# Two transformer blocks in sequence: seven quarter products in place of eight in the up and gate projections

**Profile.** One profiled execution on the slowest core, in us unless ns is written; L12 is line 12 of the kernel. 1 busy time (PEld: TensorE's weight loads), 2 busy tenths in 40 slices (PEclk: granted clock), 3 DMA queues, 4 the chain that ended last, 5 costly groups with the idle time before them and its releaser, 6 DMA issues.

```text
span 2419.9 us, 28651 instructions
## 1 busy us (share of the span) xinstructions
PE 2386.0 (99%) x11134; PEld 1944.4 (80%) x11134; DVE 1448.5 (60%) x1994; ACT 873.7 (36%) x1230; POOL 22.7 (1%) x39
## 2 busy tenths in 40 slices
PE   8999999999999999999999999999999999999998
PEld 7887888888887887888887786888888777888886
DVE  6997646444446846444446725565566776665566
ACT  4455445222223834322223625422122465222122
POOL 0000000000000000000000000000000000000000
PEclk9999999999999999999999999999999999999999
DMA  5222312322222211222222220233333211222221
GB/s 183 105 101 92 122 35 105 114 104 88 103 88 103 77 64 70 105 97 94 97 94 102 77 105 35 83 109 118 120 112 120 87 53 64 93 96 95 104 90 66
DMA packets 38811, 228.06 MB, mean 94 GB/s; under 512 B 8837, under 2 KB 8917, under 8 KB 12496
## 3 DMA queue, kind: packets, MB, share of 16 engines
q1 hardware_dynamic: 31680, 219.17, 25.3%
q0 software_dynamic: 7056, 7.86, 1.3%
HBM read 221.71 MB, written 5.24 MB: 94 GB/s over the span
## 4 chain that ended last, share of the span: by engine, by line
PE 86%; DVE 7%; ACT 5%; issue 1%; DMA 1%; SPq 0%; DVEq 0%; ACTq 0%
PE bank L710 85%; DVE w_lo L2074 2%; ACT w_hi L1483 1%; DMA w_raw<-weights_in 1%; ACT xs L1564 1%; ACT xh L1502 1%; DVE xl L2089 1%; DVE cacc L2310 1%; PE bank L1414 1%; DVE xs L2204 0%; DVE xs L2184 0%; ACT pr L1806 0%; DVE sum_x L2096 0%; DVE sum_q L2103 0%; DVE xs L2160 0%
## 5 line engine op out<-in xcount | busy, mean ns | idle before, releaser
L2074 DVE TENSOR_TENSOR w_lo<-w_raw,w_hi 128x2048 fp32r<-128x2048 f32 x200 | 458.2, 2291 | 372.7 <-ACT w_hi L1483 372.6
L710 PE MATMUL bank<-xh,w_hi 128*128 128x512 f32 x1408 | 553.6, 393 | 13.3 <-DVE w_lo L2532 6.7
L710 PE MATMUL bank<-xl,w_hi 128*128 128x512 f32 x1408 | 548.9, 390 | 0.0
L710 PE MATMUL bank<-xh,w_lo 128*128 128x512 f32 x1408 | 548.8, 390 | 0.0
L1483 ACT ACTIVATE w_hi<-w_raw 128x2048 fp32r<-128x2048 f32 x200 | 381.6, 1908 | 400.1 <-PE bank L710 394.1
L2160 DVE TENSOR_TENSOR xs<-xs,bank 128x512 f32<-128x512 f32 x448 | 294.5, 684 | 102.1 <-PE bank L710 101.1
L710 PEld LDWEIGHTS bank<-xh,w_hi 128*128 128x128 f32 x1408 | 264.8, 188 | 77.2 <-DVE w_lo L2532 6.7
L710 PEld LDWEIGHTS bank<-xh,w_lo 128*128 128x128 f32 x1408 | 264.8, 188 | 55.4
L710 PEld LDWEIGHTS bank<-xl,w_hi 128*128 128x128 f32 x1408 | 265.0, 188 | 54.3 <-issue 0.5
L710 PE MATMUL bank<-yh,w_hi 128*128 128x512 f32 x576 | 227.2, 394 | 0.4 <-DVE w_lo L2074 0.3
L710 PE MATMUL bank<-yl,w_hi 128*128 128x512 f32 x576 | 224.3, 389 | 0.0
(11 more groups left out here) (299 smaller groups left out, 2868.3 us busy)
## 6 DMA issues: line engine op xcount, KB each, us to landing
w_raw<-weights_in SPq DMA_DIRECT2D x204, 1024.0 KB, 4.8
rel_scratch<-vt POOLq DMA_DIRECT2D x8, 384.0 KB, 19.9
bias<-rel_scratch POOLq DMA_DIRECT2D x8, 256.0 KB, 3.2
y_out<-xs SPq DMA_DIRECT2D x8, 256.0 KB, 2.2
xs<-x_in SPq DMA_DIRECT2D x3, 512.0 KB, 8.7
mk<-mem_in POOLq DMA_DIRECT2D x1, 1024.0 KB, 7.3
window<-consts_in POOLq DMA_DIRECT2D x1, 576.0 KB, 6.4
xs<-x_in SPq DMA_DIRECT2D x2, 256.0 KB, 4.5
```

The source lines that it names most:

```text
L710: return pe.matmul(dst, a, b, start=start, stop=stop)
L2074: dve.tensor_tensor(w_lo[:, slot(c), :], w_raw[:, c % 2, :], w_hi[:, slot(c), :].bitcast(F32), ALU.subtract)\
```

**Timings so far.**

- median of 3 runs: 2421.45 us (2421.07 to 2422.88)
- profiled execution: span from first to last instruction: 2419.9 us; its time outside the span isn't recorded
- PE busy: 2386.0 us, 99%
- DVE busy: 1448.5 us, 60%
- ACT busy: 873.7 us, 36%
- mean granted TensorE clock: 0.999

**Computes.**

```python
for l in range(2):                                   # first block
    y = hybrid_ab_mixer(x, ...) if l == 0 else multiscale_pool_mixer(x, ...)
    x = layer_norm(ALPHA * x + y, ...)
    y = memory_cross_attention(x, mem_n, ...)        # 256 memory tokens
    x = layer_norm(ALPHA * x + y, ...)
    y = (silu(x @ ffn_wg[l]) * (x @ ffn_wu[l])) @ ffn_wd[l]          # width 2816
    x = layer_norm(ALPHA * x + y, ...)
for l in range(2):                                   # second block
    h = h + (gla_mixer if l == 0 else swa_mixer)(rmsnorm(h), ...)
    u = relu(rmsnorm(h, ln_mlp[l]) @ w_up[l])                        # width 4096
    h = h + (u * u) @ w_down[l]
return rmsnorm(h, ln_final)
```

**Change tried.** Up and gate units, but for the first of each kind in a stage, are computed by a scheme of Strassen's kind (Winograd's form). Inputs (1024), outputs (256) and tokens (512) are each halved; in place of the eight quarter products of 4 input tiles x 128 outputs x 256 tokens there are seven, some of them of sums of weight quarters and sums of token quarters. `SEVEN` numbers the units concerned: 20 in each gated stage, 14 in each plain one.

- **PE** (`seven`): seven products of 4 tiles x 3 matmuls of 256 tokens, in six fills `P1, Q1, P2, R, Q2, P3` of three banks: P in bank 0 or 1, Q in bank 2, R in bank 3. P2, P3 and Q2 accumulate on what the bank holds, so each waits until ACT has copied the value before it.
- **Weight sums** (`quad_sums`, DVE): three sums per unit into `ext` and one in place in `w_raw`, 512 elements each; their high and low parts go to `hix` and `lox`. The unit's split is cut into four pieces on ACT (`quads_hi`) and DVE (`quads_lo`): 1024, 1024, 1024 and 512 elements.
- **Token sums** (`combined_sums`, `combined_hi`, `combined_lo`): four sums of token quarters per stage, 128 x 1024 each, made once at the start of the stage. In the plain stages they are made from `xs` and the norm's gain, tile by tile.
- **Draining**: ACT copies P1, Q1, P2 and R (256 columns each) to `rb` (`partial`); DVE adds them to Q2 and P3 (`tile_sum`), in each case into one tile of 128 x 512. Silu, the product and the relu then work in SBUF.
- **MLPs**: DVE makes max(u, 0) * rstd; ACT squares it twice, once rounded into `mhh` and once in place.
- **Order**: a loop step is now up, down, gate (gated) or down, up (plain), with the down unit's split in halves; two units of a plain stage and two of a gated one run ahead of the first seven-product unit.
- **POOL**: the token sums of the gated stages lie over `memh`, `meml`, `mk` and `mv`. Memory's parts are stored to DRAM when they are made and loaded again behind ffn0's last seven-product unit, with the `window` constants behind them. The bias tables are loaded when mlp0's last seven-product unit is used.

The core of the diff (the plan of banks, the packing of the weights in quarters and the declarations left out):

```diff
@@ PE
+                def seven(tag, which, c, i=None, first=False):
...
+                    def product(f, dst, w_, x_, start=False):
+                        for k in range(4):
+                            a = slice(k * P, (k + 1) * P)
+                            last = mm3(dst, (w_[0][:, a], w_[1][:, a]), x_(k), start and k == 0, k == 3, shared=True)
+                        if f:
+                            full(last, (name, tag, which, f))
...
+                    at_piece(1)
+                    free_bank("P1")
+                    product("P1", p_[:, 0:MEM], of_unit(0), quarter(0, 0), start=True)
+                    free_bank("Q1")
+                    product(None, q_[:, 0:MEM], of_unit(1), quarter(1, 0), start=True)
+                    at_piece(2)
...
+                    product("Q1", q_[:, MEM:], of_sums(0), combined(0))
...
+                    free_bank("P2")
+                    product("P2", p_[:, 0:MEM], of_sums(1), combined(1))
+                    at_piece(3)
+                    free_bank("R")
+                    product("R", r_[:, 0:MEM], of_unit(3), combined(2), start=True)
+                    pe.wait_ge(w_lo_ready, at(i, per, c + 1))
+                    free_bank("Q2")
+                    product("Q2", q_[:, MEM:], of_sums(2), quarter(1, 1))
+                    free_bank("P3")
+                    product("P3", p_[:, 0:MEM], of_unit(2), combined(3))
...
+                def gated_step(tag, c, i=None):
+                    seven(tag, "u", up_unit(name, c), i)
+                    down(tag, down_unit(name, c - 1), c - 1, i)
+                    seven(tag, "g", gate_unit(name, c + 1), i)
+
+                def plain_step(tag, c, i=None, first=False):
+                    down(tag, down_unit(name, c), c, i)
+                    seven(tag, "u", up_unit(name, c + 2), i, first)
...
+                    up("p0", "u", U, ready)
+                    up("p1", "u", U + 1)
+                    pe.wait_ge(sem["t_lo"], t_base[name] + 4)
@@ ACT
+            def quads_hi(c, piece, i=None, units=0, sums=0):
...
+                    act.activation(w_hi[:, s_, 0:half], w_raw[:, c % 2, 0:half], ACT.Copy).then_inc(sem["hi_piece"], 1)
...
+                def partial(tag, which, f, par, i=None):
...
+                    free(act.activation(rb[:, par, to, :], half_bank(key), ACT.Copy), key)
...
+                    h = hid[:, chunk % 2, m, :]
+                    give(act.activation(hh[:, chunk % 2, m, :], h, ACT.Square), "hh_ready")
+                    act.wait_ge(sem["hh_ready"], at(i, 4, 2 * (base + chunk) + m + 1))
+                    act.activation(h, h, ACT.Square).then_inc(sem["h_squared"], 1)
@@ DVE
+            def quad_sums(c, i=None, units=0, sums=0):
...
+                dve.tensor_tensor(s1, l21, l22, ALU.add).then_inc(sem["sums_ready"], 1)
+                dve.tensor_tensor(l21, l11, l21, ALU.subtract).then_inc(sem["sums_ready"], 1)
+                made_sums(1)
+                dve.tensor_tensor(s2, s1, l11, ALU.subtract).then_inc(sem["sums_ready"], 1)
+                made_sums(3)
+                dve.wait_ge(w_lo_ready, at(i, units, c))
+                dve.tensor_tensor(s4, l12, s2, ALU.subtract).then_inc(sem["sums_ready"], 1)
...
+                def beside_up(tag, chunk, d, par, after=None, i=None):
+
+                    half_lo(d, 0, i)
+                    half_lo(d, 1, i)
+                    if after is not None:
+                        sums_of(after, i)
+                    sum_unit(tag, "u", par, i, chunk)
...
+                def beside_down(tag, n, chunk, i=None, after=None):
+
+                    quad(n, 0, i)
+                    adds(tag, (0,), i)
+                    quad(n, 1, i)
+                    rests(chunk, 0, i)
+                    adds(tag, (1,), i)
+                    quad(n, 2, i)
+                    rests(chunk, 1, i)
+                    adds(tag, (2,), i)
+                    quad(n, 3, i)
+                    adds(tag, (3, 4), i)
+                    if after is not None:
+                        sums_of(after, i)
+                    adds(tag, (5, 6, 7), i)
...
+                if gate:
+                    combined_sums()
+                    sums_of(gate_unit(name, 1))
+                    if name == "ffn0":
+                        dve.wait_ge(mem_stored, 2 * 16)
+                    combined_lo()
+                    scale_residual()
+                    for piece in range(4):
+                        quad(gate_unit(name, 1), piece)
+                    for m in range(2):
+                        key = (name, "p0", "u", m)
+                        wait_full(dve, key)
+                        wait_drained(dve, (name, "p0", "g", m))
+                        free(dve.tensor_tensor(fh[:, m, :], sil[:, m, :], bank(key)[:, :], ALU.mult), key)
...
+                else:
+                    split_lo(U + 1)
+                    combined_sums()
+                    combined_lo()
+                    first_hidden("p0", 0)
+                    split_lo(U + 2)
+                    sums_of(up_unit(name, 2))
+                    for m in range(2):
+                        rests(0, m)
+                    first_hidden("p1", 1)
@@ POOL
+            seen.next("mem_ready")
+            for part, a in enumerate((memh, meml)):
+                pool.dma_start(mem_kept[part, :, :, :], a[:, :, :].bitcast(F32)).then_inc(mem_stored, 16)
+
+            pool.wait_ge(unit_used, up_unit("ffn0", FFN_CHUNKS - 1) + 1)
+            for part, a in enumerate((memh, meml)):
+                pool.dma_start(a[:, :, :].bitcast(F32), mem_kept[part, :, :, :]).then_inc(mem_back, 16)
...
-                pool.wait_ge(unit_used, UNITS["mlp0"] + 20 + g)
+                if g == 0:
+                    pool.wait_ge(unit_used, up_unit("mlp0", MLP_CHUNKS - 1) + 1)
```

More of the change, by code:

```diff
@@ L252, in downs, with seven, put @@
+    def seven(name, tag, which, c, par):
+        key = (name, tag, which)
+        return [((*key, "P1"), par, None), ((*key, "Q1"), 2, None), ((*key, "P2"), par, None),
+                ((*key, "R"), 3, None), ((*key, "Q2"), 2, None), ((*key, "P3"), par, c)]
     def downs(name, tag, c):
         return [((name, tag, "d", m), 4 + m % 4, c if m == KT - 1 else None) for m in range(KT)]
-    def chunks(name, gated):
[L256 to L269, removed]
+    def put(fills):
+        for f in fills:
+            fill(*f)
@@ L1114, in chunks @@
                 src = xtile if gate else ytile
[L1115 to L1119, removed]
-                        for m in range(2):
[L1121 to L1131, removed]
+                th, tl = (th_x, tl_x) if gate else (th_y, tl_y)
@@ new lines, in chunks, with up @@
+                sums = 4 if gate else 2
+                per = 6 if gate else 4
+                def up(tag, which, c, ready=None):
+                    pe.wait_ge(w_lo_ready, c + 1)
+                    for m in range(2):
+                        wait_free(pe, (name, tag, which, m))
+                    for k in range(KT):
+                        if ready:
+                            ready(k)
+                        for m in range(2):
+                            last = mm3(bank((name, tag, which, m))[:, :], weights(c, k * 256 + m * P, P), src(k),
+                                       k == 0, k == KT - 1)
+                            if k == KT - 1:
+                                full(last, (name, tag, which, m))
@@ L1638, in chunks, with half_hi @@
-                if not gate:
-                    up("late", c, 2 * trips + 1)
-                    down(c + k_)
-                    c += k_ + 1
-                down(c)
+                th, tf = (th_x, tf_x) if gate else (th_y, tf_y)
+                units, sums = (6, 4) if gate else (4, 2)
+                def half_hi(c, piece, i=None):
+                    half = UNIT // 2
+                    a = slice(piece * half, (piece + 1) * half)
+                    if piece == 0:
+                        act.wait_ge(raw_loaded[c % 2], at(i, 8 * units, 16 * (c // 2 + 1)))
+                        act.wait_ge(unit_used, at(i, units, c - 1))
+                    ins = act.activation(w_hi[:, slot(c), a], w_raw[:, c % 2, a], ACT.Copy)
+                    if piece == 1:
+                        ins.then_inc(w_hi_ready, 1)
@@ L2274, in chunks @@
-                c += trips * per
-                if not gate:
-                    up("late", c, 2 * trips + 1)
-                    down("late", c + k_)
-                    c += k_ + 1
+                        wait_full(dve, key)
+                        free(dve.tensor_scalar(mh[:, chunk % 2, m, :], bank(key)[:, :], 0.0, None, ALU.max), key)
+                    for m in range(2):
+                        h = mh[:, chunk % 2, m, :]
+                        wait_drained(dve, (name, tag, "u", m))
+                        dve.tensor_tensor(h, h, rstd[:, :], ALU.mult).then_inc(sem["hf_ready"], 1)
@@ L2279, in chunks @@
+                adds(tag, (0,))
+                half_lo(down, 0)
```

(6 more changed lines are left out.)

516 lines of the change are left out of this document (410 added, 106 removed).

**Effect.** About level: a run takes 0.43% more time than it did.

The changed kernel took 2433.02 us (median of 4 runs, 2430.57 to 2434.22) beside 2421.96 us for the kernel before in the same session (4 runs, 2421.07 to 2422.88): ratio 1.0043, 95% interval 1.0029 to 1.0057. It is slower by about 11 us where 2.5 us were forecast. The profiled execution spans 2431.7 us.

What follows compares the result with a forecast made beforehand. TensorE (99% busy) was taken as the bound. From 2421.45 us, -54.4 gross gain, +21.1 bank waits and +35.8 way in sum to +2.5, so 2424 us; range 2401 to 2447, the forecast itself spread over 2413 to 2433.

Steps and rivals of the forecast that it cites:

- The gross gain: Up and gate units: 84 matmuls of 256 columns replace 48 of 512, saving 0.80 us in 68 units, 54.4 us.
- Rivals 3, 4 and 5: Respectively: 256-column pace slips to 0.125, 2453 us (8%); no 13.3 ns paid, 2348 (1%); whole gain stays, 2367 (1%).
- The gap rule of the Trainium skill: Matmul pace is columns/2.4 GHz plus about 2.5 ns; by it the units save 81 us in all.
- The bank wait: Down tile 6 waits for VectorE's third add in 44 down units, 0.48 us each, 21.1 us given back.
- Rival 1: The third add ends 0.33 us earlier, so all 44 waits at down tile 6 vanish: 2403 us, 15%.
- rival 2: VectorE's chain is longer through waits on semaphores or register values, 0.5 us more per down unit: 2447 us, 15%.
- The way in: New VectorE work before each stage's first product idles TensorE: 7.3 us per gated, 10.6 per plain stage, 35.8 us.
- the clock in the gated stages: After the 4.7 us gap the clock may fall, but the slow product fits the next wait: 0.4 us each.
- Nothing else: Memory reloads, window, bias tables and weight refills stay hidden; if bias-table cover failed, a few us before the mixer.

Runs made afterwards that it cites:

- e5: Changed kernel with VectorE's third hidden add moved up beside the second and the fourth ahead of the last split piece: 2407.55 us, ratio 0.9937.
- e4: Changed kernel plus unread products filling TensorE's gaps on the way in, 20 per gated and 36 per plain stage: 2428.45 us, ratio 1.0025.
- e1: Changed kernel with only VectorE's third hidden add moved up beside the second: 2426.81 us, ratio 1.0016 to the kernel before.
- e8: Kernel before with only the MLP part of the change (ScalarE squares twice), all units at eight products: 2422.77 us, ratio 0.9999.
- e7: Changed kernel with its MLP part undone: VectorE squares the hidden tile by one more operation, ScalarE only rounds: 2469.34 us, ratio 1.0194.
- e3: Changed kernel with VectorE's way into the gated stages reordered, next unit's first residual and hidden blocks earlier, scaling last: 2422.36 us, ratio 1.0001.

**Why the prediction was right or wrong.**

The time came out 9 us above the forecast (2433.0 for 2424.0): inside the range, at the upper edge of the 2413 to 2433 over which the forecast itself was spread. By the prediction's own limit of 0.2% it is slower, to which it gave 0.35, and not the same (0.43). The mechanisms were the right ones but for one, how long the slow pace lasts in the gated stages; two terms were too small.

**The gross gain, 54.4 us:** borne out. The pace is 0.120 us for 256 columns in the loops, and e5's piece of mlp0 agrees with the two paces to the 3.1 us of its slow start. Rivals 3, 4 and 5 are out. The gap rule of the Trainium skill that stood beside it (TensorE: Matmul & The Clock Gate, Back-to-back issue gap: columns at full clock plus about 2.5 ns, which that section gives for an isolated matmul) isn't borne out for this stream: the loops keep 13.3 ns over the columns. The prediction gives that rule two prices, a saving larger by 27 us and a time lower by 62 us; the first takes both widths by the rule, the second only the 256 columns and the measured pace for 512.

**The bank wait, 21.1 us:** its place (down tile 6), releaser (the third add), count (44) and origin (the order of DVE's queue) were right; the term was mis-sized. e5 prices it at 25.0 to 25.7 us, 0.58 each for 0.48. The ten operations ran at the paces I had taken, 0.60 and 1.13, without gaps. The tile sum began 0.28 us behind the start of the down unit where I had 0.2, and PE started 0.05 us behind its releaser and lost some 0.13 to 0.15 afterwards, where I had 0.04 and 0.11. These are hundredths, 44 times. Rival 1, which had the wait vanish, needed 0.33 us the other way; rival 2 was the side on which the error lay, at about a fifth of its size.

**The way in, 35.8 us:** it cost 40.5 (e5's stages against those of before, plus 16.0 us of gain per gated and 11.2 per plain stage): 8.8, 9.6, 11.5 and 10.6 for 7.3, 7.3, 10.6 and 10.6. The queue was right to 0.3 us: DVE's way to lo piece 0 took 15.8 us in ffn0 (425.45 to 441.21; I had 424.48 to 440.3), and PE's waits were 4.46 and 8.44 us for 4.7 and 8.4. The step that failed is the clock in the gated stages. I let the slow pace end with one product, hidden in the wait behind it, and took 0.4 us. In ffn0 it held from PE's restart at 441.27 to 448.96, far into the seven-product unit, and in ffn1 from 988.30 to 995.16:

```profile
444.74 0.58 PE L804 MATMUL bank<-xh,w_hi 128*128 128x256 f32 x1 [0.54 <-DVE fh L2731]
445.12 0.41 PE L804 MATMUL bank<-xl,w_hi 128*128 128x256 f32 x1
445.33 0.41 PE L804 MATMUL bank<-xh,w_lo 128*128 128x256 f32 x1
...
448.96 0.31 PE L804 MATMUL bank<-tl_x,hix_x 128*128 128x256 f32 x1
449.10 0.28 PE L804 MATMUL bank<-th_x,lox_x 128*128 128x256 f32 x1
```

The products behind the second wait, which nothing hides, start 0.21 us apart in place of 0.12. e4 got 2.0 us back in ffn0, and about 0.3 in ffn1, where it could not keep the clock up. In the plain stages 13 and 6 matmuls were slow, 2.6 and 1.2 us, for 2.1 each.

**Nothing else:** right. DVE's and ACT's added work is hidden apart from the two terms above; no wait for a transfer appears in the four stages, and outside them the time is the same within 1 us.

The sum with the measured terms: -54.4 + 25.0 + 40.5 = +11.1 us, the difference of the medians. The last two terms are both read from e5's stages, so that they add up to the table's 11.1 us says nothing by itself; the loop steps of e5 (44 x 0.58 = 25.6 us) bear out the second.

What I did not see is how cheap both terms are to undo. I read DVE's chain as a given, and priced its lateness; two moved lines (e5) turn the change from 11 us slower to 15 us faster. What stays open is why the clock behaves differently after like gaps (below), and whether the last 15 us of the ways in can be hidden, which wasn't tried.

**What to carry to other kernels.**

When work moves from the bound engine to another one, the busy share tells only whether it fits; write out the other engine's queue between two releases, in program order, and compare each release with the time at which it is due. If one is late by a few tenths in every loop step, first ask which entries ahead of it aren't needed yet, and move the release past all of them, together with the release behind it: with one moved alone (e1) the wait goes to the next bank. The price of an operation is that of its place, nothing beside an engine that never waits (e8) and its full length in a queue that is late (e7).

**What the runs showed of the hardware.**

- **A short wait may or may not bring the clock down.** In e3 PE waited 1.86 us in both gated stages behind a stretch at full clock. In ffn0 the matmuls behind it were 0.21 us apart up to 448.17, in ffn1 0.12 from the second on. The windows of e3:

```profile
445.00:450.00 5.00, 5.00 (x32) 5.00 (x32) 4.18 (x7) 2.21 (x5) 0.00 (x0) 0.68 0.32 80
...
986.00:991.00 5.00, 5.00 (x42) 5.00 (x43) 5.00 (x8) 3.01 (x7) 0.00 (x0) 1.00 0.31 87
```

- **The return isn't of one length either.** After the same 8.44 us of idle time 13 matmuls were slow in mlp0 and 6 in mlp1.
- **Products whose result nobody reads keep the clock up:** 36 of 512 columns in a gap of 8.4 us left it at 1.00, at no cost to the path (e4): in mlp0 the first down product starts 19.6 us behind the second unit's first matmul with them as without.
- **A late release costs PE about 0.2 us beyond its lateness** (0.05 ahead of the first matmul, the rest behind it). In the plain step above the release is 0.40 us late (1662.03 for 1661.63) and e5's step is 0.58 us shorter; in a gated step it is 0.59.
